# Thirty of 72 conditioning chunks as row sums on VectorE, four others moved to the delta output's projection

### What does this kernel compute?

```python
mod   = silu(c)     @ w_mod[layer] + b_mod[layer]      # 1024 -> 6 * 1024, three layers in all
mod_c = silu(c_ctx) @ w_mod[layer] + b_mod[layer]      # the same for the context
sh1, sc1, g1, sh2, sc2, g2 = split(mod, 6)
h   = rmsnorm(x,   w1) * (1 + sc1) + sh1
hc  = rmsnorm(ctx, w1) * (1 + csc1) + csh1
x   = x + g1 * mixer(h, hc)
x   = x + g2 * swiglu(rmsnorm(x, w2) * (1 + sc2) + sh2)
ctx = ctx + cg1 * ...                                  # the context likewise, where a later layer reads it
```

### What does the change do?

In the list of 72, chunks 0 to 23 belong to the first block's layer, 24 to 47 and 48 to 71 to the two layers of the second block. Chunks 10 to 23 and 56 to 71, thirty in all, leave TensorE. Their weights are laid out with output features on partitions and the 1,024 inputs along the row. The latent condition vector, the same on every partition, is loaded and passed through SiLU; VectorE multiplies a row by it, sums it and adds the bias in one instruction, two instructions of 128x1024 per chunk. The context's values of these chunks are not computed. Where the new chunks stand in the stream: two behind `w_in`, one behind each of the eight `w_gate` chunks of the gate stage, four in the first feed-forward, sixteen in the second. Of the 42 chunks left on TensorE, four go from the delta levels to the place before the delta output's projection, which has `mod(6)` in place of `mod(2)`; the four before the first delta step and five of the six at `w_in` are gone. The chunks of the attention, of the last feed-forward and those sprinkled in the feed-forwards no longer exist.

```diff
-MODS = 3 * 24
+MOD_IDS = tuple(range(10)) + tuple(range(24, 56))
+MODS = len(MOD_IDS)
+ROW_IDS = tuple(range(10, 24)) + tuple(range(56, 72))
+ROWS_G, ROWS_0 = 10, 14
...
-MOD_LEVELS = (1, 3, 5)
+MOD_LEVELS = (1, 4)
...
-def sprinkled(nm, j):
-
-    return {"1": (4, 10, 18), "2": (2,)}.get(nm, ()).count(j)
+def row_chunk(nm, j):
+
+
+    return {"0": {1: 10, 3: 11, 5: 12, 7: 13}, "1": {j: 13 + j for j in range(1, 17)}}.get(nm, {}).get(j)
...
+    def rows_mod(i):
+
+        chunk("rmod", i)
+        chunks[-1]["rows"] = i
...
     for j in range(6):
         split("w_in", j, [("qkv", 2 * j), ("qkv", 2 * j + 1)])
-        mod()
+        if j == 2:
+            mod()
...
+    rows_mod(0)
+    rows_mod(1)
     add("gt", 0)
...
             split("w_gate", 4 * b + j, [(gate, 2 * j), (gate, 2 * j + 1)])
+            rows_mod(2 + 4 * b + j)
...
-        if s == 0:
-            mod(4)
-        else:
+        if s > 0:
...
     load("w_o", 0, [("wo", 0), ("wo", 1)])
-    mod(2)
+    mod(6)
     for j in range(2):
         chunk("w_dn_out", j)
...
                 if old["last"] is not None:
                     sp.wait_ge(psum_full, old["last"] + 1)
+                if old["name"] == "rmod":
+                    summed(sp, old["i"])
...
+        def row_sums(i):
+
+            lay, c = ROW_IDS[i] // 24, ROW_IDS[i] % 24
+            which = 2 if i >= ROWS_0 else int(i >= ROWS_G)
+            n = rmod_at[i]
+            dve.wait_ge(sem("cond_ready"), which + 1)
+            chunk_landed(dve, n)
+            for e in range(2):
+                w = raw[n % RAW][:, D * e:D * e + D]
+                o = 2 * c + e
+                V.tensor_tensor_reduce(w, w, cond[which][:], 1.0, S("bmod")[:, 48 * lay + o:48 * lay + o + 1],
+                                       ALU.mult, ALU.add, mods[:, lay, o, 0:1]).then_inc(sem("row_sums"), 1)
...
-        def gates(gate):
+        def gates(gate, first):
             for m in range(KD):
                 ahead(gate, m)
-
-        gates("g1")
+                if m % 2:
+                    row_sums(first + m // 2)
+
+        gates("g1", 2)
```

More of the change, by code:

```diff
@@ L188, in ffn @@
                     spread(early)
-                mod(sprinkled(name, j))
+                if row_chunk(name, j) is not None:
+                    rows_mod(row_chunk(name, j))
             for mp in range(KD // 2):
@@ L528, in build @@
     oacc = sb("oacc", [P, 4, L], a2 + 7168)
+    cond = (sb("cond0", [P, D], a2 + 8192), sb("cond1", [P, D], arena + 15360), sb("cond2", [P, D], arena + 15360))
     GRb = sb("GRb", [P, 2, 4, CH], arena + 9216)
@@ L643, in chunk_landed, with summed @@
         eng.wait_ge(landed[n % RAW], 16 * (n // RAW + 1))
+    rmod_at = [n for n, ch in enumerate(chunks) if ch["name"] == "rmod"]
+    def summed(eng, i):
+        eng.wait_ge(sem("row_sums"), 2 * i + 2)
     def entry_split(eng, e):
@@ L757, in _ @@
                     sp.wait_ge(psum_full, old["last"] + 1)
+                if old["name"] == "rmod":
+                    summed(sp, old["i"])
                 for e in old["entries"]:
                     entry_split(sp, e)
+            if (ch["name"], ch["i"]) == ("w_in", 8):
+                sp.dma_start(cond[0][:], dram["cond"][0]).then_inc(sem("cond_in"), 16)
+            if (ch["name"], ch["i"]) == ("rmod", ROWS_G):
+                full(sp, "ydn", KD - 1)
+                sp.dma_start(cond[1][:], dram["cond"][0]).then_inc(sem("cond_in"), 16)
+            if (ch["name"], ch["i"]) == ("rmod", ROWS_0):
+                full(sp, "abo", KD - 1)
+                sp.dma_start(cond[2][:], dram["cond"][1]).then_inc(sem("cond_in"), 16)
             src = dram[ch["name"]][ch["i"]]
@@ L957, in mod_one @@
                     j = k % 4
-                    o = SMALL["cvec"][0] + 16 * min(n // 24, 1) + 2 * k
+                    o = SMALL["cvec"][0] + 16 * min(MOD_IDS[n] // 24, 1) + 2 * k
                     ins = nc.tensor.matmul(b[32 * j:32 * j + 32, 0:256], small[:, o:o + 32],
@@ L1083, in ffn @@
                         spread(early)
-                    mod(sprinkled(nm, j))
                 for m in range(KD):
@@ L1098, in _ @@
         hdense_pair([("qkv", 0), ("qkv", 1)], "a1")
-        mod()
         for m in range(2, 12):
             hdense(("qkv", m), LAT if 4 <= m < 8 else ALL)
-            if m % 2:
+            if m == 5:
                 mod()
@@ L1654, in mod, with condition @@
                     free(A(modrow[:, n % 2, :], bank("modrow", n)[:, 0:256], ACT.Copy), "modrow", n)
+        def condition(i):
+            act.wait_ge(sem("cond_in"), 16 * (i + 1))
+            A(cond[i][:], cond[i][:], ACT.Silu).then_inc(sem("cond_ready"), 1)
         def square(name, k, nm_res, dst=sqh):
@@ L1724, in ffn @@
                         ahead("fb" + nm, j)
-                        mod(sprinkled(nm, j))
+                        if j == 0 and nm in "01":
+                            condition(1 + int(nm))
                     if j > k0:
@@ L1774, in _ @@
                   ACT.Silu).then_inc(sem("conv_done"), 1)
-            if m < 12 and m % 2:
+            if m == 5:
                 mod()
@@ L1800, in _ @@
                     free(A(zsave[:, i, :], bank("z", i)[:, 0:L], ACT.Silu), "z", i)
+                    if i == 3:
+                        condition(0)
                 elif what == "scc":
@@ L2198, in mod @@
                     full(dve, "modcol", n)
-                    lay, c = n // 24, n % 24
+                    lay, c = MOD_IDS[n] // 24, MOD_IDS[n] % 24
                     o = 48 * lay + 2 * c
@@ L2212, in mod @@
                                                     ALU.add, ALU.mult))
+        def row_sums(i):
[9 more added lines that the diff above has]
+                                       ALU.mult, ALU.add, mods[:, lay, o, 0:1]).then_inc(sem("row_sums"), 1)
+            if c == 19:
+                summed(dve, i)
+                k = 2 * lay + 1
+                link(V.scalar_tensor_tensor(coef[:, k, :, 0], mods[:, lay, 32:40, 0], 1.0,
+                                            S("gain")[:, 8 * k:8 * k + 8], ALU.add, ALU.mult))
         def inverse(name):
@@ L2262, in ffn @@
                         ahead("fb" + nm, j)
+                        if row_chunk(nm, j) is not None:
+                            row_sums(row_chunk(nm, j))
                         evacuated(dve, "fa" + nm, j)
@@ L2272, in ffn @@
                                         gh[:, i - k0, c0:T].bitcast(F32), ALU.subtract).then_inc(sem("g_split" + nm), 1)
+                if nm == "0":
+                    summed(dve, ROWS_0 - 1)
                 for m in range(KD):
@@ L2369, in _ @@
         ahead("g1", 0)
+        row_sums(0)
+        row_sums(1)
         dve.wait_ge(sem("eG"), 1)
@@ L2383, in _ @@
             free(V.tensor_tensor(merged[:, m, :], bank("ysc", m)[:, 0:L], gate0[:, m, :], ALU.mult), "ysc", m)
-        gates("g2")
+        gates("g2", 6)
         for m in range(KD):
@@ L2555, in _ @@
         mod(2)
+        summed(dve, ROWS_G - 1)
         for m in range(KD):
@@ L2913, in _ @@
                      "ao", w_)
+        summed(dve, len(ROW_IDS) - 1)
         project("ato", 2, (LT,))
@@ L2939, in _tiles, with _rows @@
         n // 256, P, 2 * k)
+def _rows(w):
+    k, n = w.shape
+    return np.ascontiguousarray(w.T.reshape(n // 256, 2, P, k).transpose(0, 2, 1, 3)).reshape(n // 256, P, 2 * k)
 def _tokens(x):
@@ L3082, in ffn_in @@
         return _tiles(w.reshape(D, 2, KF, P).transpose(0, 2, 1, 3).reshape(D, 2 * FF))
+    w_mod = (a["w_mod"][0], a["ada_w_2"][0], a["ada_w_2"][1])
     arrays = {
@@ L3086, in layout @@
         "x": _tokens(a["x"][0]), "ctx": _tokens(a["ctx"][0]), "ctx_2": _tokens(a["ctx_2"][0]),
-        "mod": np.concatenate([_chunks(w, 256) for w in (a["w_mod"][0], a["ada_w_2"][0], a["ada_w_2"][1])]),
+        "mod": np.concatenate([_chunks(w, 256) for w in w_mod])[list(MOD_IDS)],
+        "rmod": np.concatenate([_rows(w) for w in w_mod])[list(ROW_IDS)],
+        "cond": np.stack([np.broadcast_to(a[k][0], (P, D)) for k in ("c", "c_2")]),
         "w_in": _tiles(w_in_cols), "w_ba": _chunks(ba, P), "w_mg": _chunks(mg, P),
```

### Where does the old version spend its time?

One profiled execution on the slowest core, in us unless ns is written; L12 is line 12 of the kernel. 1 busy time (PEld: TensorE's weight loads), 2 busy tenths in 40 slices (PEclk: granted clock), 3 DMA queues, 4 the chain that ended last, 5 costly groups with the idle time before them and its releaser, 6 DMA issues.

```text
span 1875.3 us, 34682 instructions
## 1 busy us (share of the span) xinstructions
PE 1758.4 (94%) x14792; PEld 1515.0 (81%) x14792; DVE 852.4 (45%) x1703; ACT 747.0 (40%) x1316; POOL 499.1 (27%) x268
## 2 busy tenths in 40 slices
PE   4998998998799999899999899999999989999998
PEld 2778997887679999687788667888888776689998
DVE  1856226675353333534587724222222356744333
ACT  3553522333245465422545334212212344754443
POOL 0245322122024434114233112222222211124443
PEclk8998999999899999999999999999999999999999
DMA  8543345432365545323221232323222336045553
GB/s 326 210 161 115 113 157 194 146 114 92 135 252 180 186 176 179 136 70 134 79 73 41 91 125 107 128 90 112 99 103 96 124 129 254 17 158 183 183 187 123
DMA packets 36583, 261.61 MB, mean 140 GB/s; under 512 B 4048, under 2 KB 4176, under 8 KB 6224
## 3 DMA queue, kind: packets, MB, share of 16 engines
q1 hardware_dynamic: 36432, 259.40, 38.0%
HBM read 258.34 MB, written 1.05 MB: 138 GB/s over the span
## 4 chain that ended last, share of the span: by engine, by line
PE 84%; DVE 7%; ACT 3%; DMA 3%; issue 2%; POOL 1%; SPq 0%; DVEq 0%; ACTq 0%
PE ps L908 20%; PE ps L910 19%; PE ps L909 19%; PE ps L959 3%; PE ps L935 2%; DMA raw<-in_mod 1%; PE ps L925 1%; PE ps L927 1%; PE ps L926 1%; PE ps L1275 1%; PE ps L1263 1%; DVE h_lo L2244 1%; PE ps L967 1%; ACT wh L1644 1%; PE ps L1281 1%
## 5 line engine op out<-in xcount | busy, mean ns | idle before, releaser
L783 POOL TENSOR_TENSOR wl<-raw,wh 128x1024 fp32r<-128x1024 f32 (+1 forms) x179 | 426.6, 2384 | 1126.8 <-ACT wh L1644 1126.8
L908 PE MATMUL ps<-h_hi,wh 128*128 128x256 f32 (+1 forms) x1696 | 547.3, 323 | 6.2 <-POOL wl L783 5.2
L909 PE MATMUL ps<-h_lo,wh 128*128 128x256 f32 (+1 forms) x1696 | 542.4, 320 | 0.0
L910 PE MATMUL ps<-h_hi,wl 128*128 128x256 f32 (+1 forms) x1696 | 542.2, 320 | 0.0
L1644 ACT ACTIVATE wh<-raw 128x1024 fp32r<-128x1024 f32 (+1 forms) x330 | 342.2, 1040 | 407.1 <-PE ps L910 306.9
L908 PEld LDWEIGHTS ps<-h_hi,wh 128*128 128x128 f32 x1696 | 324.3, 191 | 33.2 <-POOL wl L783 6.6
L910 PEld LDWEIGHTS ps<-h_hi,wl 128*128 128x128 f32 x1696 | 324.3, 191 | 22.7
L909 PEld LDWEIGHTS ps<-h_lo,wh 128*128 128x128 f32 x1696 | 324.5, 191 | 22.1
L2185 DVE TENSOR_TENSOR wl<-raw,wh 128x1024 fp32r<-128x1024 f32 (+1 forms) x151 | 189.2, 1253 | 251.3 <-ACT wh L1644 250.9
L908 PE MATMUL ps<-gh,wh 128*128 128x256 f32 (+1 forms) x528 | 169.2, 320 | 0.0
L909 PE MATMUL ps<-gl,wh 128*128 128x256 f32 (+1 forms) x528 | 168.1, 318 | 0.0
(11 more groups left out here) (437 smaller groups left out, 2600.5 us busy)
## 6 DMA issues: line engine op xcount, KB each, us to landing
raw<-in_mod SPq DMA_DIRECT2D x72, 1024.0 KB, 5.1
raw<-in_ffn_in SPq DMA_DIRECT2D x66, 1024.0 KB, 4.8
raw<-in_ffn_out SPq DMA_DIRECT2D x24, 1024.0 KB, 4.8
raw<-in_w_in SPq DMA_DIRECT2D x16, 1024.0 KB, 4.9
raw<-in_w_gate SPq DMA_DIRECT2D x12, 1024.0 KB, 4.8
raw<-in_w_ab SPq DMA_DIRECT2D x12, 1024.0 KB, 4.8
raw<-in_ffn_out SPq DMA_DIRECT2D x12, 768.0 KB, 4.3
raw<-in_w_at SPq DMA_DIRECT2D x5, 1024.0 KB, 5.2
```

The lines of the kernel that those rows point to most:

```text
L783: nc.gpsimd.tensor_tensor(wl[e % SPLIT][:, 0:entries[e]["words"]], part(e), wh[e % SPLIT][:, 0:entries[e]["words"]].bitcast(F32), ALU.subt ...
L908: nc.tensor.matmul(b[:, cols], wh[e % SPLIT][:, w], xh(k), start=(k == 0), stop=False)
L909: nc.tensor.matmul(b[:, cols], wh[e % SPLIT][:, w], xl(k), start=False, stop=False)
L910: ins = nc.tensor.matmul(b[:, cols], wl[e % SPLIT][:, w], xh(k), start=False, stop=(k == nk - 1))
```

### How long did it take before?

| | |
|---|---|
| time, median of 3 | 1874.7 us (1874.34 to 1878.34) |
| profiled execution: its own time, its span | 1877.16 us, 1875.3 us |
| busy TensorE, VectorE, ScalarE, GpSimd | 94%, 45%, 40%, 27% of the span |
| chain that ended last | TensorE 84%, VectorE 7%, ScalarE 3%, DMA 3% |
| conditioning products (L959), all 72 chunks | 3% of the chain; waits for their weights 1% |
| subtract of 128x1024 on VectorE (L2185) | 1253 ns each |
| DMA over the span, best fortieth of the span | 140 GB/s, 326 GB/s |
| longest wait of the chain for a weight in the attention's projections | 8.25 us, for `in_w_at` at 1554.37 us |

### Did it help?

New time over old: 1.0252, so slower.

The changed kernel took 1921.14 us (median of four runs, 1918.44 to 1929.52) where the kernel before took 1874.52: ratio 1.0252, 95% interval 1.0218 to 1.0286. It is slower by about 47 us; the profiled executions differ by 41.4 us of span.

What follows compares the result with a forecast made beforehand. TensorE was taken to bound the kernel nearly everywhere, with the chain on a transfer at three places. Gains of 45 us less 23 us of charges gave 22 us; it predicted 1851 us, range 1832 to 1868.

Steps and rivals of the forecast that it cites:

- 45 us gained and 23 lost: Whole kernel: gains from chunks taken off TensorE 45 us, charges for loads and held buffers 23 us, so 22 us faster.
- 10 us for the gate stage and 3 for the first feed-forward: Charges there: eight more megabytes make about 250 GB/s, and each new chunk holds one of three buffers about 2.6 us.
- 12 us in the first delta step: Gain there: four chunks go before the levels and one from them; the chain waits 5.53 and 7.76 us for conditioning weights.
- 14 forecast: Attention's projections: nine chunks go and the chain's 8.25 us wait for query weights shortens; gain 14 us.
- The second feed-forward gained 5.6 (4): Inside the second feed-forward: three chunks leave TensorE; gain 4 us.
- the qkv projections 6.3 (7): Dense qkv projections: five chunks leave TensorE; gain 7 us.
- the three later delta steps 3.5 (4): Later delta steps: one chunk less in each; gain 4 us.
- The four chunks moved ahead of the delta output's projection: Output projection, already bound by transfers: four more 1 MB chunks go ahead of its weights through three buffers; charge 10 us.
- The strongest way to be slower: Gate stage and first feed-forward starved, 36 us; output projection loses 16; at most 40 gained: 1887 us; slower 0.12.

### Why was the prediction wrong?

The forecast was 1851 us, faster by 24 (its own terms, 45 us gained and 23 lost, make 22 and so 1853); the kernel before took 1874.5 us and the changed one 1921.1. The gate stage is the stretch of the Fourier part and the two gates, for which eight weight chunks and ten of the new row chunks come through the same three load buffers.

**The main cause.** The order of VectorE's program made the weight loads of the gate stage serial. A row chunk holds one of three load buffers until VectorE has summed it, and its sum stood behind the split of the *next* weight chunk; the weight chunk after that could not be asked for until then. So in three rounds of the chain a weight chunk was asked for only 11.7 to 11.9 us after the one before it: 4.8 us of flight, two ScalarE splits, one VectorE split, two sums of 1.2 us. At the front of the stage the same order held back the second weight chunk, and ScalarE, whose program has that chunk's split ahead of its copies for the Fourier part, let TensorE wait 11.3 us. The gate stage grew from 112.2 to 159.2 us, with 36.6 us of idle time on TensorE where there was none: those 11.3 us, 23.0 us in five waits for a split weight, and a rest. With nothing altered but the place of the sums, one tile earlier in VectorE's program (the same bytes, buffers and work), the stage took 122.9 us, these waits fell from 11.3 and 23.0 us to 0.7 and 5.4, the first feed-forward took 148.1 us instead of 163.3, and the kernel 1870.5 us, 0.3% under the kernel before where the changed kernel was 2.5% over it.

**The step that failed: 10 us for the gate stage and 3 for the first feed-forward.** The forecast priced the gate stage by an average (141 GB/s plus eight megabytes is about 250, near the best slice of 326; with the sums earlier the stage moved 205) and the hold of a buffer by the length of the reading, 2.6 us. Average bandwidth was no guide: with the row chunks' transfers cut to a sixteenth the gate stage still took 161.1 us (of the first feed-forward's loss it did take away 7.1 of 16.4 us). The reading was not the hold: a row chunk kept its buffer for 23.2 us from being asked for (234.17) to the end of its sums (257.37), and the sums were 2.5 of it. With each sum taken over 64 of its 1,024 inputs the stage still took 153.1 us. A buffer's hold is flight, then everything that the reading engine has ahead of the reading in its program, then the reading; the second term was left out. With the sums earlier the kernel pays 10.7 us in the gate stage (122.9 less 112.2) and 1.2 in the first feed-forward (148.1 less 146.9), close to the 10 and 3 forecast; that it pays them for the reasons forecast was not shown.

In the first feed-forward the same hold acts through the load queue's order: there is one row chunk in every three chunks, so each but the first asks for the buffer of the row chunk before it, and the weight chunk behind it in the queue waits too. The timeline of the changed kernel shows the end of a sum, the row load that it lets go, and the weight load right behind:

```profile
646.47 3.38 DVE L2254 CUSTOM_DVE_ANT_0 raw<-raw,cond,small 128x1024 f32<-128x1024 f32 x1
...
649.88 0.33 SPq L789 DMA_DIRECT2D raw<-in_rmod  x1
650.30 14.74 SPq L789 DMA_DIRECT2D raw<-in_ffn_out  x4
```

The second feed-forward has sixteen such chunks and lost nothing (375.5 to 369.9 us, shorter by its dropped products): its products run over 512 columns instead of 256, and its TensorE was busy for 372.4 of 375.5 us before and 365.8 of 369.9 after. That its longer products hide the hold was not tried by itself.

**A gain that was misread: 12 us in the first delta step.** The forecast added up two transfers on the chain of the kernel before, 5.53 and 7.76 us, as waits of TensorE. A transfer's length on the chain is its flight, and an engine can work during it: TensorE was busy for 3.1 of the 5.5 us and for 6.6 of the 7.8. TensorE's own timeline in the kernel before says how long it stood still for these loads (in brackets: idle time and releaser):

```profile
300.84 1.50 PE L959 MATMUL ps<-raw,small 128*32 128x256 f32 x16 [1.80 <-DMA raw<-in_mod]
...
325.70 1.07 PE L959 MATMUL ps<-raw,small 128*32 128x256 f32 x16 [0.32 <-DMA raw<-in_mod]
...
328.18 1.07 PE L959 MATMUL ps<-raw,small 128*32 128x256 f32 x16 [0.42 <-DMA raw<-in_mod]
```

That is 2.5 us in all, not 13.3. Moreover the four chunks ahead of the levels filled time in which VectorE prepared the levels. Without them TensorE waits 5.8 us for VectorE instead, and the first level runs slowly (the changed kernel):

```profile
338.60 1.12 PE L1272 MATMUL ps<-const_all,d_Xc 64*64 64x64 f32 x16 [3.92 <-DVE d_Xc L2502]
341.60 1.12 PE L1272 MATMUL ps<-const_all,d_Xc 64*64 64x64 f32 x16 [1.88 <-DVE d_Xc L2502]
343.06 1.97 PE L1287 MATMUL ps<-d_TTc,d_Xc 64*64 64x64 f32 x32 [0.34 <-issue]
...
360.68 1.15 PE L1287 MATMUL ps<-d_TTc,d_Xc 64*64 64x64 f32 x32
```

The same 32 products took 1.97 us after these waits and 1.15 later, and the granted clock of the step is 0.87 where it was 0.96. TensorE's busy time fell by 5.0 us and its idle time grew by 2.5. So the first delta step gained 2.5 us (42.7 to 40.2), and 3.8 in the kernel with the sums earlier.

**What held.** The attention's projections gained 13.1 us (14 forecast). That was the dropped products, not the wait of 8.25 us for query weights that the forecast counted on as well: TensorE's busy time there fell by 13.8 us and its idle time grew by 0.7, and in the kernel before it shows no wait for a load in this stretch. The second feed-forward gained 5.6 (4), the qkv projections 6.3 (7), the three later delta steps 3.5 (4). The four chunks moved ahead of the delta output's projection cost 10.7 us there (10); with them put back alone that stretch fell from 50.5 to 41.0 us. The gains together came to about 36 us instead of 45, the losses to 77 instead of 23. So the order alone does not account for the whole miss: with the sums earlier the kernel took 1870.5 us, still above the 1868 at the upper end of the forecast, and the misread first delta step is about the size of the gains that are missing.

**The other side.** The strongest way to be slower was named: held buffers that starve the gate stage and the first feed-forward, at 3 us for each of twelve new chunks. It was what happened, at 63 us over fourteen chunks (47.0 in the gate stage and 16.4 in the first feed-forward, 4.5 a chunk), and it got a chance of 0.12 only. Following one row chunk through VectorE's program and the three buffers, with the 4.8 us of flight that the profile of the kernel before gives, would have shown the order of the round.

### What carries over to other kernels?

When an additional item goes into a ring of load buffers, write down for one round who gives the buffer back and what stands ahead of that in its engine's program; the hold counts from the request to the release, and the order of two instructions may be worth more than the work of both. Place the reader of a short-lived item ahead of anything that waits for a later item of the same ring. And before a transfer on the chain is counted as a gain, look up the idle time that the waiting engine shows for it.

### What did the runs show of the hardware?

VectorE's sum of 128x1024 from two SBUF operands took 1.27 us alone and 3.38 us when it met a GpSimd split: the one at 646.47 lasted until 649.85, beside

```profile
645.85 2.92 POOL L811 TENSOR_TENSOR wl<-raw,wh 128x1024 fp32r<-128x1024 f32 x1 [1.59 <-ACT wh L1668]
```

which ended at 648.77, so the sum ended 1.08 us after the split did. VectorE's own splits met it too: in the gate stage the one at 240.99 took 2.17 us beside a GpSimd split that lasted until 242.08, so it also ended 1.08 us after; one that met none took 1.22 us, at 230.08. The Trainium skill, page "SBUF — State Buffer", section "SBUF: two separate sides", says that a VectorE instruction with two SBUF inputs and a GpSimd instruction that reads SBUF take turns on a shared pair of ports, and that the one that starts second blocks until the other has ended; this trace agrees, with 3.38 us against 1.27.

Waits of TensorE cost more than their length here. In the gate stage the same 778 matmuls were busy 112.2 us before (granted clock 0.98), 122.6 us with 36.6 us of idle time between them (0.88), and 114.5 us when the sums stood earlier (0.97). In the first delta step of the changed kernel 32 products took 1.97 us at a granted clock of 0.50 (1.2 GHz), behind waits of 3.92 and 1.88 us with 1.12 us of products between them, and 1.15 us at a granted clock of 1.00 (2.4 GHz) later. The Trainium skill, page "TensorE: Matmul & The Clock Gate", section "Part 1: The HAM clock gate (the "warmup" mystery)", has an idle TensorE fall back from 2.4 to 1.2 GHz; this trace agrees, with 0.50 behind the waits and 1.00 later.
